# Latent mixer, heads 2 to 7: the sum of the squared key from a rounded part and a remainder, in two single passes

### Which function is being tuned?

```python
kv = (rms_norm(c_kv, kv_a_gain) @ w_kvb).reshape(B, S, B_HEADS, NOPE_DIM + V_DIM)
k_nope, v = kv[..., :NOPE_DIM], kv[..., NOPE_DIM:]
k = jnp.concatenate([k_nope, jnp.broadcast_to(k_rope[:, :, None, :], ...)], -1)
q = rms_norm(q, q_gain)
k = rms_norm(k, k_gain)          # mean of k*k over 128 + 64 elements, for each token and head
...
s = jnp.einsum('bqhd,bkhd->bhqk', qblk, k).astype(jnp.float32) * scale
p = jax.nn.softmax(s, axis=-1)
o = jnp.einsum('bhqk,bkhd->bqhd', p.astype(v.dtype), v)
```

### Which lines change?

For heads 2 to 7 ScalarE, behind the square, waits for it and copies it into a rounded `fp32r` tile `b_sh`. VectorE subtracts that from the square into a second tile, `b_sl`, at r = 3 ahead of the maximum of that step. The full-precision matmul over `sq` becomes two single-pass matmuls over `b_sh` and `b_sl`, which wait for the subtraction and no longer for the square. Heads 0 and 1 stay as they were. The two tiles lie where the split latents `b_lh` and `b_ll` lay.

```diff
+        b_sh = at("b_sh", [P, 2, T], arena + 72 * KB, F32R)
+        b_sl = at("b_sl", [P, 2, T], arena + 76 * KB, F32R)
...
             def b_key_sum(h):
 
-                pe.wait_ge(*after("P_sq", h))
+                pe.wait_ge(*(after("P_sq", h) if h < 2 else after("B_kq", h - 1)))
                 if h:
                     pe.wait_ge(*after("P_ln", h - 1))
-                nc.tensor.matmul(bank(6), ones[:], sq[:, h % 2, :], start=True, stop=False)
+                if h < 2:
+                    nc.tensor.matmul(bank(6), ones[:], sq[:, h % 2, :], start=True, stop=False)
+                else:
+                    nc.tensor.matmul(bank(6), ones_r[:], b_sh[:, h % 2, :], start=True, stop=False)
+                    nc.tensor.matmul(bank(6), ones_r[:], b_sl[:, h % 2, :], start=False, stop=False)
                 nc.tensor.matmul(bank(6), ones_r[:], b_krq[:], start=False, stop=True).then_inc(S["P_ms"], 1)
...
                 A(sq[:, h % 2, :], b_kn[:, h, :], ACT.Square).then_inc(S["P_sq"], 1)
+                if h >= 2:
+                    act.wait_ge(*after("P_sq", h))
+                    A(b_sh[:, h % 2, :], sq[:, h % 2, :], ACT.Copy).then_inc(S["B_kg"], 1)
...
+            def b_square_low(h):
+                dve.wait_ge(*after("B_kg", h - 1))
+                V.tensor_tensor(b_sl[:, h % 2, :], sq[:, h % 2, :], f32(b_sh[:, h % 2, :]), ALU.subtract).then_inc(S["B_kq"], 1)
...
                 if m % 16 == 0:
                     dve.wait_ge(*after("Q_rq", m // 16))
+                if r == 3 and h + 2 < HEADS:
+                    b_square_low(h + 2)
                 b_max(m)
                 if m:
                     b_probs(m - 1)
```

### What did one profiled run look like?

One profiled execution on the slowest core, in us unless ns is written; L12 is line 12 of the kernel. 1 busy time (PEld: TensorE's weight loads), 2 busy tenths in 40 slices (PEclk: granted clock), 3 DMA queues, 4 the chain that ended last, 5 costly groups with the idle time before them and its releaser, 6 DMA issues.

```text
span 2551.5 us, 30785 instructions
## 1 busy us (share of the span) xinstructions
PE 2448.0 (96%) x11210; PEld 1967.1 (77%) x11210; DVE 1440.6 (56%) x2082; ACT 1039.0 (41%) x1553; POOL 38.9 (2%) x32
## 2 busy tenths in 40 slices
PE   7999999999999998999999999999989878999997
PEld 6788888877888876888888878888867646788886
DVE  7766666657556556857556564323355794433334
ACT  5555555533223235853223332222344564322232
POOL 0000000000000000000000000000002030000000
PEclk9999999999999999999999999999989989999999
DMA  4222222224444422024444522322322202233231
GB/s 153 67 75 74 75 74 74 76 97 156 136 147 154 167 80 74 1 74 149 159 138 148 167 87 91 106 96 94 101 67 77 70 1 67 74 99 107 84 107 66
DMA packets 71243, 249.54 MB, mean 98 GB/s; under 512 B 9824, under 2 KB 10336, under 8 KB 70752
## 3 DMA queue, kind: packets, MB, share of 16 engines
q1 hardware_dynamic: 68912, 247.28, 29.2%
q10 hardware_dynamic: 2224, 0.79, 0.1%
HBM read 245.94 MB, written 2.10 MB: 97 GB/s over the span
## 4 chain that ended last, share of the span: by engine, by line
PE 90%; DVE 6%; ACT 2%; issue 1%; DMA 0%; DVEq 0%; SPq 0%; ACTq 0%
PE psum L408 27%; PE psum L410 27%; PE psum L409 27%; PE psum L452 1%; PE psum L799 1%; PE psum L484 1%; PE psum L510 1%; PE psum L503 1%; DVE small L2157 1%; DVE cexp L1713 1%; DVE m_w L2152 0%; PE psum L860 0%; DVE w_lo L1542 0%; DVE x L2045 0%; PE psum L486 0%
## 5 line engine op out<-in xcount | busy, mean ns | idle before, releaser
L408 PE MATMUL psum<-h_hi,w_hi 128*128 128x512 f32 x1832 | 731.8, 399 | 24.3 <-DVE h_lo L1512 11.9
L410 PE MATMUL psum<-h_hi,w_lo 128*128 128x512 f32 x1832 | 718.7, 392 | 0.0
L409 PE MATMUL psum<-h_lo,w_hi 128*128 128x512 f32 x1832 | 718.3, 392 | 0.0
L936 ACT ACTIVATE w_hi<-raw 128x1024 fp32r<-128x1024 f32 x385 | 405.2, 1055 | 600.4 <-PE psum L410 599.6
L1542 DVE TENSOR_TENSOR w_lo<-raw,w_hi 128x1024 fp32r<-128x1024 f32 x385 | 466.8, 1221 | 162.7 <-ACT w_hi L936 160.8
L408 PEld LDWEIGHTS psum<-h_hi,w_hi 128*128 128x128 f32 x1832 | 347.5, 190 | 103.6 <-issue 30.2
L410 PEld LDWEIGHTS psum<-h_hi,w_lo 128*128 128x128 f32 x1832 | 347.1, 189 | 74.3
L409 PEld LDWEIGHTS psum<-h_lo,w_hi 128*128 128x128 f32 x1832 | 347.7, 190 | 73.3 <-issue 3.1
L2023 DVE TENSOR_TENSOR s_s<-s_g,psum 128x512 f32<-128x512 f32 x44 | 30.3, 688 | 305.0 <-issue 241.4
L410 PE MATMUL psum<-f_hi,w_lo 128*128 128x512 f32 x512 | 199.2, 389 | 0.0
L408 PE MATMUL psum<-f_hi,w_hi 128*128 128x512 f32 x512 | 199.2, 389 | 0.0
(11 more groups left out here) (320 smaller groups left out, 3154.1 us busy)
## 6 DMA issues: line engine op xcount, KB each, us to landing
raw<-stream SPq DMA_DIRECT2D x385, 512.0 KB, 3.5
ada_raw<-ada_in SPq DMA_DIRECT2D x72, 512.0 KB, 4.0
x<-x_in SPq DMA_DIRECT2D x2, 1024.0 KB, 6.4
out<-x SPq DMA_DIRECT2D x8, 256.0 KB, 2.0
a_mask<-mask_in SPq DMA_DIRECT2D x1, 1024.0 KB, 9.3
crow<-crow_in SPq DMA_DIRECT2D x2, 512.0 KB, 5.0
gatew<-gate_in ACTq DMA_DIRECT2D x2, 256.0 KB, 3.6
a_cos<-rope_in SPq DMA_DIRECT2D x1, 256.0 KB, 7.7
```

Source lines behind the costliest of these rows:

```text
L408: nc.tensor.matmul(o, whi, xh, start=start, stop=False)
L409: nc.tensor.matmul(o, whi, xl, start=False, stop=False)
L410: return nc.tensor.matmul(o, wlo, xh, start=False, stop=stop)
L936: A(w_hi[:, slot(u0), :], raw[:, slot(u0), :], ACT.Copy).then_inc(S["hi"], 1)
```

### How long did it take before?

| | before |
|---|---|
| time, median of 3 runs | 2555.61 us (2555.38 to 2556.12) |
| time of the profiled execution | 2553.31 us |
| its span | 2551.5 us |
| TensorE (PE) busy | 2448.0 us, 96% |
| VectorE (DVE) busy | 1440.6 us, 56% |
| ScalarE (ACT) busy | 1039.0 us, 41% |
| chain that ended last | PE 90%, DVE 6%, ACT 2%, issue 1% |

### What was expected?

The prediction took TensorE to bound the loop over heads; passes save 2.4 to 3 us, but waits and late maxima leave each head about 0.5 us longer, six of them 3 us on 2555.6, giving 2558.5 us, range 2554 to 2562.5 us.

### What happened to the run time?

Run time stayed within half a per cent, up by 0.24%.

With the change the kernel takes 2561.84 us (median of 14 runs, 2560.29 to 2564.78). The kernel before, in 14 runs beside them, takes 2556.02 us. The ratio is 1.0024 with an interval of 1.0017 to 1.0032, that is 4.3 to 8.2 us slower.

A forecast was written before the change was run, and what follows sets the result against it.

The forecast's parts named there:

- The likeliest outcome: Whole kernel: a difference of no more than 0.2% from 2555.6 us, at a chance of 0.81.
- TensorE bounds the loop: Loop over heads of the latent mixer: TensorE's matmuls run back to back, full-precision sum 0.86 and 0.99 us.
- two single passes would save 0.40 us: Sum of the squared key, six heads: two passes take 0.46 us; gain at most about 2.4 to 3 us.
- The operands aren't ready in time: Before the sum: copy and subtraction end late, so TensorE waits some 0.75 us or 1.1 us a head.
- VectorE takes up the work late: VectorE after its key remainders: waits 0.3 to 0.7 us for the copy, starts the maximum 0.9 to 1.4 us late.
- slack: VectorE against TensorE in the loop: about 0.59 us a head absorbs delay, so 0.3 to 0.8 us stay.
- the forecast of 0.5 us a head: Loop over heads: by either count a head becomes about 0.5 us longer, six of them 3 us.
- way to a slower end: Every head like the later one, late maxima delaying exponentials and transposes: 1 to 1.2 us a head, about 2562 us.

### Why was the prediction right, and where its size was off?

2558.5 us was predicted, with 2554 to 2562.5 us as the range, and 2561.84 us was measured: slower, as forecast, and inside the range, but by twice the step, 5.8 us instead of 2.9 us. The likeliest outcome, a difference within 0.2% at a chance of 0.81, did not come: the ratio is 1.0024, over 0.2%, which had 0.16, though its interval of 1.0017 to 1.0032 begins below that.

**TensorE bounds the loop, and two single passes would save 0.40 us in each of six heads, 2.4 to 3 us at most: right but somewhat large.** With the two passes alone, the split work left out, the loop fell from 92.52 to 90.57 us, 1.95 us or 0.33 us a head: 0.40 us where the square was ready, and 0.28 us in every second head, where the first pass still waited for it. The Trainium skill's page "FP8 and Floating Point Precision", section "TensorE Precision Notes", says that true FP32 takes four passes through the array. The trace agrees: 0.86 us in the chain for the full-precision sum, 0.23 us for one single pass.

**The operands aren't ready in time, and TensorE waits 0.75 us in one head and 1.1 us in the next: right in fact, wrong as the price.** The waits were 0.86 to 0.87 us and 1.28 to 1.30 us in turn, after a first one of 1.62 us, 6.8 us in six. Less the 1.95 us that the passes save, that nearly adds up to the 5.2 us of the loop. But with the full-precision sum put back, the split left where it was and TensorE waiting for no remainder, the loop was still 97.01 us against 97.70 with the change and 92.52 before. TensorE's wait is where the loss shows, not where it is made.

**VectorE takes up the work late, starts the maximum 0.9 to 1.4 us late, and about 0.59 us of that a head is slack: the start was right, the slack was not there.** This is the term that was mis-sized. The subtractions waited 0.34 to 0.78 us for the copy, where 0.3 to 0.7 us were forecast, and the maximum came as late as forecast. The wait that had been read as slack, of the maximum two steps later for TensorE's scores, was 0.59 to 0.87 us before and still 0.40 to 0.41 us after the change, so some 0.3 us of it were used. Nor does using it up keep the loop short: with the full-precision sum put back that wait was gone in five heads, and the loop was still 97.01 us. The late work reaches the next head without passing that wait: the maxima of the two steps ahead of it delay their exponentials, and from there ScalarE, which goes straight on through root, scaled key and exponentials, delays the next square. So the forecast of 0.5 us a head became 0.82 us from one head to the next, and 1.4 us in the first; 5.2 us in the loop where 3 us were forecast.

The prediction had named this as its way to a slower end: late maxima that delay exponentials and transposes too, at 1 to 1.2 us a head, about 2562 us. The delayed exponentials are what came. The size didn't: a head took some 0.6 and 1.1 us more in turn, and TensorE waited no longer for its transposes than before. That 2562 us is so close to the median is in part luck, for the loop alone is 5.2 us.

**The main cause.** The split of the square was put at a place where ScalarE and VectorE already hand the work to each other within a step: VectorE's key remainders, then the maximum, then ScalarE's exponential, then the head output, and VectorE again, round by round in a closed ring. The copy (0.64 us) and the remainder (0.69 us) stand one behind the other between the exponential of one step and the maximum of the next. This ring became the longest path of the loop, which took 97.70 us with the change against 92.52 before: in the chain of waits TensorE's matmuls give way to these two engines from 1040 to 1092 us, over half of the loop. With square, copy and subtraction formed earlier, in steps where each engine had idled, and everything else the same, the loop took 90.85 us: all but 0.28 us of what the passes alone reach, and 6.85 us less than with the change. ScalarE's copy alone, with the full-precision sum and no subtraction, took 92.47 us and cost nothing. With square and copy early and only the subtraction left ahead of the maximum the loop took 94.70 us, so in this order the lateness of the copy is 3.0 us of the 6.85 and the place of the subtraction 3.85. In that last kernel the ring was another one, of VectorE and TensorE, 11.46 us a head.

Not shown: how much of the 5.8 us between the medians lies outside the loop. The profiled pair has 1.9 us there; the kernel with the early copy has 2.2 us in the loop but lies 4.7 us above before. A subtraction behind the maximum instead of ahead of it, at the same step, wasn't tried.

The Trainium skill's page "Perfetto Trace Analysis", section "Identifying the Most-Contended Engine", takes an engine's share of busy time as the measure for VectorE and ScalarE. That didn't warn here: before the change they were busy 69.45 and 70.97 us of 88.90 in the loop, 78 and 80%, and yet 0.6 to 0.7 us more a head on each, at the wrong place, set the pace of a loop that TensorE had filled.

### What carries over to other kernels?

Before work moves from a full engine to one with idle time, find at which instruction that engine idles and what it waits for there: the work fits only if it stands in front of that wait, and if its inputs are ready when it comes up. An idle time takes in a delay only if the delay has to pass it; here the late maxima went on through the other engine and round it. To price such a change, add up the ring of hand-overs from one round to the next with the new pieces in it, and compare the round with the one that is there; and if the work can be formed some steps earlier, form it there.

### What did the runs show of the hardware that was not expected?

The 3.2 us that the kernel after is late when the loop begins came in part from TensorE's clock, in a stretch where nothing was changed. At the start of the latent mixer TensorE waited 3.81 us for the split of its weights in both kernels. The 5.7 us from the next matmul on, before and then after (busy time of each engine, then the granted clock, DMA share and GB/s):

```profile
956.80:962.50 5.70, 5.63 (x19) 4.57 (x20) 4.86 (x6) 2.79 (x4) 0.00 (x0) 0.74 0.58 184
```

```profile
957.50:963.20 5.70, 5.67 (x13) 4.51 (x14) 4.82 (x6) 2.79 (x4) 0.00 (x0) 0.50 0.52 184
```

Before, the clock rose from 1.2 to 2.4 GHz within the stretch (mean 0.74 of full speed, 19 matmuls recorded); after, it stayed at 1.2 GHz throughout (0.50, 13 matmuls). The kernel after was 0.66 us late at the first of these matmuls and 2.12 us late at the sum that follows them, at 965.89 us against 963.77, so 1.5 of the 3.2 us were lost here. The Trainium skill's page "TensorE: Matmul & The Clock Gate", section "What's actually happening", says that the point at which the clock rises differs from run to run of the same kernel. These two traces fit that, though they are of two kernels. The kernel before alone shows as much: in one set of 29 of its runs the granted clock, as a mean over the run, was 0.985 in the three between 2551.79 and 2551.99 us, and 0.982 to 0.984 in those from 2553.09 to 2558.86 us. So a difference of 1 to 3 us says little in these kernels without a trace of the stretch that was changed.
